# Loading expert weights in half slots of 512 KB instead of whole slots of 1 MB

**Profile.** How to read it: one execution, slowest core, us unless ns; L and a number is a source line. 1 busy time by engine, 2 the same in 40 slices (tenths; PEclk the granted TensorE clock), 3 DMA queues, 4 the chain that set the end, 5 groups by cost and what they waited for, 6 DMA issues and landing times.

```text
span 2859.0 us, 29410 instructions
## 1 busy us (share of the span) xinstructions
PE 2633.1 (92%) x12358; PEld 1936.5 (68%) x12358; DVE 1232.5 (43%) x1725; ACT 844.2 (30%) x1176; POOL 443.4 (16%) x353
## 2 busy tenths in 40 slices
PE   8999999999999999999999999999978668877774
PEld 6888887658888888888876578888864337532221
DVE  4333346525544345434375245534333664431114
ACT  4222332354322243222322543222232432210011
POOL 3201230003211232112200032202110002000001
PEclk9999999999999999999999999999989779989996
DMA  4233252102432323332322012333221000469992
GB/s 156 89 103 103 74 203 74 45 1 90 160 118 103 110 96 152 129 117 96 111 89 74 1 59 109 151 109 122 99 89 41 30 0 3 164 244 422 422 411 104
DMA packets 56217, 348.31 MB, mean 122 GB/s; under 512 B 6258, under 2 KB 6258, under 8 KB 19602
## 3 DMA queue, kind: packets, MB, share of 16 engines
q1 hardware_dynamic: 48690, 317.59, 29.6%
q0 software_dynamic: 4944, 20.40, 2.0%
q10 hardware_dynamic: 2448, 8.39, 0.7%
HBM read 329.59 MB, written 16.78 MB: 121 GB/s over the span
## 4 chain that ended last, share of the span: by engine, by line
PE 86%; DVE 5%; DMA 3%; ACT 2%; issue 2%; POOL 1%; POOLq 0%; SPq 0%; DVEq 0%; ACTq 0%
PE psum L201 86%; DMA expert_ring<-moe_in 1%; PE psum L204 1%; DMA expert_ring<-moe_down 1%; ACT mixer_arena L220 1%; DVE x L231 1%; DVE mixer_arena L228 1%; DVE mixer_arena L223 1%; ACT mixer_arena L219 1%; POOL square_sum L223 1%; DVE square_sum L231 1%; DVE mixer_arena L231 0%; DVE small L240 0%; DVE w_lo L223 0%; ACT h_hi L220 0%
## 5 line engine op out<-in xcount | busy, mean ns | idle before, releaser
L201 PE MATMUL psum<-h_hi,w_hi 128*128 128x512 f32 x1904 | 751.9, 395 | 11.2 <-ACT h_hi L220 9.5
L201 PE MATMUL psum<-h_lo,w_hi 128*128 128x512 f32 x1904 | 744.5, 391 | 2.0 <-POOL h_lo L223 1.1
L201 PE MATMUL psum<-h_hi,w_lo 128*128 128x512 f32 x1904 | 743.8, 391 | 0.0
L223 DVE TENSOR_TENSOR w_lo<-ring,w_hi 128x1024 fp32r<-128x1024 f32 x358 | 459.5, 1293 | 659.5 <-ACT w_hi L220 659.0
L220 ACT ACTIVATE w_hi<-ring 128x1024 fp32r<-128x1024 f32 x358 | 370.6, 1039 | 777.4 <-PE psum L201 732.2
L201 PEld LDWEIGHTS psum<-h_hi,w_hi 128*128 128x128 f32 x1904 | 359.2, 189 | 92.7 <-issue 15.7
L201 PEld LDWEIGHTS psum<-h_lo,w_hi 128*128 128x128 f32 x1904 | 359.2, 189 | 82.7 <-issue 4.2
L201 PEld LDWEIGHTS psum<-h_hi,w_lo 128*128 128x128 f32 x1904 | 358.9, 188 | 74.8
L201 PE MATMUL psum<-hidden_hi,w_hi 128*128 128x512 f32 x704 | 273.9, 389 | 0.0
L201 PE MATMUL psum<-hidden_lo,w_hi 128*128 128x512 f32 x704 | 273.9, 389 | 0.0
L201 PE MATMUL psum<-hidden_hi,w_lo 128*128 128x512 f32 x704 | 273.9, 389 | 0.0
(11 more groups left out here) (197 smaller groups left out, 2118.0 us busy)
## 6 DMA issues: line engine op xcount, KB each, us to landing
ring<-ffn_in SPq DMA_DIRECT2D x88, 1024.0 KB, 5.4
expert_ring<-moe_in SPq DMA_DIRECT2D x64, 1024.0 KB, 23.9
ring<-ffn_out SPq DMA_DIRECT2D x32, 1024.0 KB, 4.9
expert_ring<-moe_down SPq DMA_DIRECT2D x32, 1024.0 KB, 25.5
ring<-w_mod SPq DMA_DIRECT2D x24, 1024.0 KB, 4.9
ring<-mix_w_in SPq DMA_DIRECT2D x20, 1024.0 KB, 4.9
ring<-ffn_out SPq DMA_DIRECT2D x16, 512.0 KB, 4.3
ring<-mix_w_out SPq DMA_DIRECT2D x8, 1024.0 KB, 5.0
```

Of the source, the lines that this page charges most:

```text
L201: return self.e.matmul(out, lhsT, rhs, start=start, stop=stop, skip_group_check=loose) if self.e else UNBUILT
L223: return self.e.tensor_tensor(out, a, b, op) if self.e else UNBUILT
```

**Starting point.**

| what | before |
|---|---|
| median of 3 runs | 2862.86 us (2861.29 to 2865.99) |
| the profiled execution's own time | 2860.88 us |
| span of the profiled execution | 2859.0 us |
| mean granted TensorE clock | 0.959 |
| TensorE matmul busy over the span | 2633.1 us (92%) |
| DMA, all queues, over the span | 348.31 MB, mean 122 GB/s |
| weight loads of the expert stage | 64 of gate and up, 32 of down, 1024 KB each |
| median from issue to landing | 23.9 us (gate and up), 25.5 us (down) |

**Reference program.**

```python
def block_ffn(args):
    xb_i, e = args
    return (jax.nn.silu(xb_i @ w_gate[e]) * (xb_i @ w_up[e])) @ w_down[e]

yb = lax.map(block_ffn, (xb, block_expert)).reshape(P, D)
out = jnp.zeros((T + 1, D), yb.dtype).at[buf_tok].add(yb * buf_w[:, None])
```

**Modification.** Each slot is split into two halves of 512 KB (128 partitions x 4 KB). A half has its own load, its own signal of arrival, and for gate and up its own release. A half of a gate and up slot holds two contraction tiles; a half of a down slot holds one. The loads of a part come in the order first halves of both experts, second halves of both experts. Gate and up wait half by half; a down product still waits for all four halves of its pair, and releases them together. The signals of arrival are shared with those of the extra blocks for experts with more than 64 tokens.

```diff
-            self.full = [signal(f"{name}_expert_slot{i}_full", 16) for i in range(MOE_SLOTS)]
+            self.full = [signal(f"{name}_expert_slot{i}_full", 16, same=plain.full[i] if plain else None)
+                         for i in range(2 * MOE_SLOTS)]
...
+    def half_slot(blk, b0, part, h, ab):
+
+        return 2 * moe_slot(blk, b0, part, 0) + 2 * h + ab
+
+    def half_tile(n):
+        return moe_ring[:, n // 2 % MOE_SLOTS, n % 2 * SUB:(n % 2 + 1) * SUB]
...
-                if n >= MOE_SLOTS:
-                    e.wait_ge(*S.used.at(n - MOE_SLOTS))
-                e.dma_start(moe_ring[:, n % MOE_SLOTS, :], w).then_inc(*S.full[n % MOE_SLOTS].inc(n))
+                    c = (part * SLOT if part < 2 else 0) + h * SUB
+                    if n >= 2 * MOE_SLOTS:
+                        e.wait_ge(*S.used.at(n - 2 * MOE_SLOTS))
+                    i = n % (2 * MOE_SLOTS)
+                    e.dma_start(half_tile(n), w[:, c:c + SUB]).then_inc(*S.full[i].inc(n))
...
-                n = [moe_slot(blk, b0, part, ab) for ab in range(2)]
-                for ab in range(2):
-                    e.wait_ge(*S.full[n[ab] % MOE_SLOTS].at(n[ab]))
                 e.wait_ge(*(S.copied_a, S.copied_v)[part].at(blk))
-                for k in range(4):
-                    c = (4 * part + k) * P
+                for h in range(2):
+                    n = [half_slot(blk, b0, part, h, ab) for ab in range(2)]
                     for ab in range(2):
-                        m = e.matmul(psum[HALVES[ab], 2 + i % 2, :], x_turned[i % 2][:, c + ab * HALF:c + (ab + 1) * HALF],
-                                     moe_ring[:, n[ab] % MOE_SLOTS, k * T:(k + 1) * T], part + k == 0, part == 1 and k == 3)
-                m.then_inc(*S.used.inc(*n, *[("gate", blk)] * part))
+                        e.wait_ge(*S.full[n[ab] % (2 * MOE_SLOTS)].at(n[ab]))
+                    for k in range(2):
+                        c = (4 * part + 2 * h + k) * P
+                        for ab in range(2):
+                            m = e.matmul(psum[HALVES[ab], 2 + i % 2, :],
+                                         x_turned[i % 2][:, c + ab * HALF:c + (ab + 1) * HALF],
+                                         half_tile(n[ab])[:, k * T:(k + 1) * T], part + h + k == 0, part + h + k == 3)
+                    m.then_inc(*S.used.inc(*n, *[("gate", blk)] * (part * h)))
...
-            i, n = blk - b0, [moe_slot(blk, b0, 2, ab) for ab in range(2)]
-            for ab in range(2):
-                e.wait_ge(*S.full[n[ab] % MOE_SLOTS].at(n[ab]))
+            i, n = blk - b0, [[half_slot(blk, b0, 2, k, ab) for ab in range(2)] for k in range(2)]
+            for k in range(2):
+                for ab in range(2):
+                    e.wait_ge(*S.full[n[k][ab] % (2 * MOE_SLOTS)].at(n[k][ab]))
```

More of the change, by code:

```diff
@@ L2468, in build, with __init__ @@
     class BlockSignals:
-        def __init__(self, name):
+        def __init__(self, name, plain=None):
             self.gathered = [signal(f"{name}_gathered{i}", 16) for i in range(NG)]
             self.stored = [signal(f"{name}_stored{i}", 16) for i in range(NO)]
-            self.full = [signal(f"{name}_expert_slot{i}_full", 16) for i in range(MOE_SLOTS)]
+            self.full = [signal(f"{name}_expert_slot{i}_full", 16, same=plain.full[i] if plain else None)
+                         for i in range(2 * MOE_SLOTS)]
             self.turned, self.copied_a, self.copied_v = (signal(f"{name}_{n}") for n in ("turned", "turned_a", "turned_v"))
@@ L2478, in __init__ @@
             self.out_a, self.out_v = signal(f"{name}_out_a"), signal(f"{name}_out_v")
-    plain_blocks, more_blocks = BlockSignals("blocks"), BlockSignals("more")
+    plain_blocks = BlockSignals("blocks")
+    more_blocks = BlockSignals("more", plain_blocks)
     HALVES = slice(0, HALF), slice(HALF, P)
@@ L2497, in blocks_sync @@
         for blk, part in order:
-            for ab in range(2):
[L2499 to L2512, removed]
-                if n >= MOE_SLOTS:
-                    e.wait_ge(*S.used.at(n - MOE_SLOTS))
-                e.dma_start(moe_ring[:, n % MOE_SLOTS, :], w).then_inc(*S.full[n % MOE_SLOTS].inc(n))
+            for h in range(2):
+                for ab in range(2):
+                    n = half_slot(blk, b0, part, h, ab)
+                    if n < first or limit is not None and n >= limit:
+                        continue
+                    if b0 == 0:
+                        expert = 2 * blk + ab
+                    else:
+                        half = 2 * (blk - b0) + ab
+                        if half not in numbers:
+                            numbers[half] = e.value_load(bexp_u[0:1, half:half + 1], 0, EXPERTS - 1)
+                        expert = numbers[half]
+                    w = io["moe_down" if part == 2 else "moe_in"]
+                    w = w[expert] if b0 == 0 else w[bass.DynSlice(expert, 1)].rearrange("a p c -> (a p) c")
+                    c = (part * SLOT if part < 2 else 0) + h * SUB
[3 more added lines that the diff above has]
+                    e.dma_start(half_tile(n), w[:, c:c + SUB]).then_inc(*S.full[i].inc(n))
     def blocks_gpsimd(e, S, b0, b1):
@@ L2572, in down @@
                 for k in range(2):
-                    c = k * D + half * T
                     for ab in range(2):
                         m = e.matmul(psum[HALVES[ab], 6 + half, :], hidden_T[i % 2][:, k * P + ab * HALF:k * P + (ab + 1) * HALF],
-                                     moe_ring[:, n[ab] % MOE_SLOTS, c:c + T], k == 0, k == 1)
-                m.then_inc(*S.used.inc(("down", blk, half), *n * half))
+                                     half_tile(n[k][ab])[:, half * T:half * T + T], k == 0, k == 1)
+                m.then_inc(*S.used.inc(("down", blk, half), *(n[0] + n[1]) * half))
         turn(b0)
@@ L2854, in moe_sync @@
             e.dma_start(io["h_rows"][t * P:(t + 1) * P, :], rows_buf[t]).then_inc(*rows_stored.inc(t))
-        blocks_sync(e, plain_blocks, 0, NPAIR, first=MOE_SLOTS)
+        blocks_sync(e, plain_blocks, 0, NPAIR, first=2 * MOE_SLOTS)
         def more_weights(e, S, b0, b1):
@@ L2977, in sync @@
         e.wait_ge(*y_lo_v.at(("gdn", 1)))
-        blocks_sync(e, plain_blocks, 0, NPAIR, limit=MOE_SLOTS)
+        blocks_sync(e, plain_blocks, 0, NPAIR, limit=2 * MOE_SLOTS)
         moe_sync(e)
```

**Outcome.** Run time stayed within half a per cent, up by 0.28%.

The change made the kernel slower: 2872.69 us (median of 20 runs, 2863.87 to 2876.22) against 2862.90 us for the kernel before (20 runs, 2857.21 to 2868.32), a ratio of 1.0028 with a 95% interval of 1.0019 to 1.0036, or +8.0 us (0.0028 x 2862.9; 5.4 to 10.3). The two medians lie 9.8 us apart; the text goes by the ratio.

What follows compares the result with a forecast made beforehand. The prediction took the DMA engines to bound the kernel in the expert stage. Costlier 4 KB rows (+4.9 us) less an earlier start (2.5 us) gave +2.4 us, about 2865 us, range 2859 to 2872.

Steps and rivals of the forecast that it cites:

- What bounds the stage: Expert stage, 2545 to 2785: DMA engines bound it, about 101% busy; smaller releases mid-stage only lengthen a never-empty queue.
- The rows: Reloads of the expert stage: rows shrink from 8 KB to 4 KB; at the stores' rate 2.3% more, +4.9 us.
- The signals: Reloads of the expert stage: every load ends in its own signal, 85 more, counted as a cost without separate size.
- The early start: Start of the expert stage: half the first part's products are done by about 2537.0, so reloads start some 2.5 us earlier.
- The end: End of the expert stage: the last down product still waits for all four of its halves, so nothing is gained.
- the likeliest case: Whole kernel: time within 0.2% of before, about 2865 us, chance 0.65.
- The way to the slower side: Reloads of the expert stage: halves cost what gathers cost, 5% more, +10.7 - 2.5 us, 2871 us; slower had chance 0.28.

**Why the prediction was right and where it was wrong.**

The main cause of the slowdown is the shorter row. With the kernel before left as it was, and only each load's rows cut from 8 KB to 4 KB, the full DMA stream of the expert stage fell from 422 to 412 GB/s, the rate it has with the change, and the stage took 262.6 us and not 257.1, 5.5 of the 8.5 us that the change adds there. The whole kernel rose by 0.13% (0.02 to 0.24) in that run, from 2863.21 to 2867.16 us, and by 0.28% (0.19 to 0.36) with the change. With the same rows and twice the loads, waits and releases left whole, the rate was 412 GB/s again and the stage 263.9 us, but the kernel rose by 0.30% (0.13 to 0.46). So the traces put most of the loss on the rows, while by the times alone their share can be anything from a small part to nearly all.

- **What bounds the stage.** The forecast said that the DMA engines do and that releases by half bring nothing in the middle. That held: the share is full in both traces (1.02 before, 1.03 after), and TensorE's earlier readiness only became waiting: ahead of its products it idled 49.3 us before (from 2555 to 2792) and 51.3 us after (from 2560 to 2806).
- **The rows.** The forecast priced the halves by the output stores, whose rows have 4 KB already, 39.2 us of engine time a MB against 38.4 for the loads: +4.9 us. The mechanism was right and the size too small: loads with 4 KB rows take 39.9, between the stores and the gathers (40.3). From the first reload's issue to the last landing the stream grew from 247.9 to about 254.7 us, +6.8; of this the rows alone gave +5.8 and doubling the loads on top of them 0.9. Engine time a MB rose by 4% and the rate fell by 2.4% only, since the share of all queues together went up as well, from 1.02 to 1.03; engine time is thus no price by itself.
- **The signals.** The forecast counted the added signals among the costs. They cost nothing that the rate shows: 412 GB/s both with one load a slot and with two.
- **The early start.** Forecast 2.5 us, measured 1.8: the first reload is issued 3.64 us after the first product and not 5.46. The half was read off the weight loads of the first eight products, which run at half clock (0.50 from 2534 to 2536), without the time until these were done. The stream also set in more thinly, 315 GB/s over its first 10 us and 352 before, which takes back some 0.9 us of the gain and is part of the +6.8.
- **The end.** This is the step that failed: the forecast said that the end gains nothing, and took it as unchanged. It lost 3.4 us: the last product ended 7.2 us after the last landing, not 3.8. Where TensorE waited for each whole part, its idle time ahead of the last two down products came in pieces of 2.12 and 1.71 us. With waits by half it takes gate and up as they arrive, finishes sooner, and idles 4.13 us in one piece until the down weights come. The granted clock falls from 1.00 to 0.50 in that piece, the second last down takes 6.02 us and not 3.65, and the last one has to follow it; this is 2.4 of the 3.4 us. A second trace of the change showed it again (3.38 us idle, 6.65 us). With whole waits put back, or with useless products in the gap, the same down takes 3.65 us and the stage 262.8 and 263.4 us in place of 265.6 and 265.9. The remaining 1 us or so is not the clock's: in these two runs the last product still ends 4.9 and 5.0 us after the last landing. The second last down starts only 3.7 to 3.8 us ahead of that landing there, as with the change, and started 4.9 us ahead of it before; why was not tried. That the long wait makes the second last down slow is shown in the traces; its share of the kernel's time is not, for the medians of 2867.70 and 2870.01 us against 2870.63 for the change have intervals that overlap.

The sum forecast was +4.9 - 2.5 = +2.4 us, about 2865 us, with no change beyond 0.2% as the likeliest case (0.65). It came out as +6.8 - 1.8 + 3.4 = +8.4 us in the traces and +8.0 us in the times. The likeliest case was wrong: the kernel became slower by 0.28% (0.19 to 0.36). The range forecast, 2859 to 2872 us, holds the time that the ratio gives (1.0028 x 2862.86 = 2870.9 us), while the median of 20 runs lies 0.7 us above it. The way to the slower side that was named, halves as dear as the gathers, +8.2 us, came to 2871 us by luck: its price was too high for the rows, and the loss at the end, which it left out, made up the difference.

The Trainium skill says that whether products stay warm is decided by the loop nest, and shows a DMA wait ahead of each product as the bad case (TensorE: Matmul & The Clock Gate, "Loop structure matters more than you think"). The traces agree, with an addition: the idle time ahead of the last two groups of products was hardly longer in sum (2.12 and 1.71 us before, 4.13 us after), but it came in one piece. The length of a wait doesn't decide alone: with whole waits put back 16 products took 5.35 us after a wait of 1.97 us, and with the gap filled another 16 took 3.65 us after one of 2.94 us. What decides there the runs don't show.

**What to carry to other kernels.**

Where a stream of loads already keeps the DMA engines full, as here, look for the gain of finer loads at its two ends only, so price the ends first and the row length second: here 4 KB rows cost 2.4% of the rate and the earlier start was worth 1.8 us. If releases are to be finer, keep the long rows, and look at what TensorE does with the time it gains: idle time drawn together into one wait can cost the clock of the work that follows, and where that work ends the stage, it is on the path.

**What the runs showed of the hardware that was not expected.**

- Bringing each slot by two loads of 64 partitions with 8 KB rows, in place of one of 128, took the stream from 422 to 264 GB/s with the engines' share still full (1.02), and the kernel from 2863.21 to 3012.27 us. The Trainium skill says that 64 partitions reach no more of the SBUF's ports than 32 do (SBUF — State Buffer, "Door 1: The DMA port swizzle"). The Trainium skill also says that two loads, one for each half, don't make up for it (SBUF — State Buffer, "Can I just issue two DMAs to hit both halves?"). The run agrees with the second; which ports were used no run here shows.
- The time of one issue on the SyncE queue changed with the shape of a load: a median of 432 ns for gate and up loads of 128 rows of 8 KB, 1058 ns for 128 rows of 4 KB, 2358 ns for 256 rows of 4 KB, and 1042 ns for 64 rows of 8 KB. The number of rows alone does not order these. Transfers into the ring had a median of 24.2 us from issue to landing before, 16.9 us with the change. In the middle of the stage the DMA share stayed full all the same (1.03); whether the longer issues made the start of the stream thinner, and why an issue takes longer, was not tried.
